# A decoder layer on eight cores: the sample's first norm and projection put into the loop's first pass, the third block's tokens given tiles of their own

## What was changed

- The sample's first norm, transposes and input projection leave the prologue for the loop's pass b = 1, on PE, ACT and in the bank ring; its window sums and state products on DVE move there too, and its small loads and stores on SyncE follow.
- The token tiles of block 2 (n = 8 to 11) have buffers of their own, slots 4 to 7 (`xh`), at the place of `w_in`'s first four staging tiles. They are loaded before block 0's `u_out`. The sample becomes token tile 12 instead of 8.
- `T8s` moves to the upper half of `w_out`'s place, so `w_out`'s load is issued after the copy to `T8m`, not before it.
- On ACT, the copies of block 0's projection precede two scalings of block 1, block 2's squares and two scalings precede block 1's copies, and block 0's squares come before the sines.
- POOL's 1/rms of the first norm takes two tiles in one instruction.
- In the pass b = 1, DVE's first residual add comes before the window sums of block 2, behind the sample's part.

```diff
-    T8s = sb("T8s", [128, T8, 2 * NQ, 16], BF16, H0)
+    xh = [sb("xh%d" % i, [128, D], F32, H0 + 4096 * i) for i in range(4)]
...
+    T8s = sb("T8s", [128, T8, 2 * NQ, 16], BF16, o_ + 8192)
...
-    SAMP1 = 8
-    t1 = lambda b, t: 4 * b + t + (1 if b >= 2 else 0)
+    SAMP1 = 12
+    t1 = lambda b, t: 4 * b + t + (1 if b >= 3 else 0)
...
-    X1SLOT = (0, 1, 2, 3, 0, 1, 2, 3, 0, 1, 2, 3, 0, 1, 0, 2, 3)
-    x1t = lambda n: (x1 + x1b)[X1SLOT[n]]
+    X1SLOT = (0, 1, 2, 3, 0, 1, 2, 3, 4, 5, 6, 7, 0, 1, 2, 3, 0)
+    x1t = lambda n: (x1 + x1b + xh)[X1SLOT[n]]
...
# SyncE
             before1 = x1before(n)
+            if 8 <= n < 12:
+                e.wait_ge(s_wic, n - 7)
...
-        for n in range(4, 8):
+        for n in range(4, 12):
             x1_load(n)
         u_out(0)
         u_in(0)
...
-        x1_load(8)
-        x1_load(9)
-        e.wait_ge(s_g, 2)
-        e.dma_start(out=g2B[:], in_=g2b_d).then_inc(s_g2b, 16)
-        e.dma_start(out=pst[:], in_=pstl_d).then_inc(s_pst, 16)
-        e.dma_start(out=h0[:], in_=h0_d).then_inc(s_h0, 16)
-        for n in range(10, 13):
+        for n in range(12, 16):
             x1_load(n)
         u_out(1)
...
         u_in(1)
-        e.wait_ge(s_sie, 1)
-        for x in range(8):
-            e.dma_start(out=uS8[112:128, x, :, :], in_=uTs[16 * x:16 * x + 16, :, :]).then_inc(s_us8, 16)
-        x1_load(13)
-        x1_load(14)
+        e.dma_start(out=g2B[:], in_=g2b_d).then_inc(s_g2b, 16)
+        e.wait_ge(s_xn1, 12)
+        e.dma_start(out=pst[:], in_=pstl_d).then_inc(s_pst, 16)
+        e.dma_start(out=h0[:], in_=h0_d).then_inc(s_h0, 16)
         y_out(0)
         y_in(0)
-        x1_load(15)
         x1_load(16)
...
             if b < last:
                 u_out(b + 1)
+            if b == 1:
+                e.wait_ge(s_sie, 1)
+                for x in range(8):
+                    e.dma_start(out=uS8[112:128, x, :, :], in_=uTs[16 * x:16 * x + 16, :, :]).then_inc(s_us8, 16)
...
# TensorE (the lines taken out ahead of block 2's norm1_tr stand now in the loop)
             if b >= 2:
                 norm2_tr(b - 2)
+            if b == 1:
+                e.wait_ge(s_xn1, SAMP1 + 1)
+                transposes(("tr1", "s"), xn1[SAMP1 % 2], NS, s_tr1)
+                e.wait_ge(s_te1, SAMP1 + 1)
+                take(("i", "s"))
+                for m in range(8):
+                    for k in range(8):
+                        ins = e.matmul(rb(("i", "s"))[:, m * NS:(m + 1) * NS], lhsT=w_in[:, k, m * 128:(m + 1) * 128], rhs=hTs[:, k, :], start=(k == 0), stop=(k == 7))
+                ins.then_inc(s_si)
...
# ScalarE
         for n in range(4, 8):
             square1(n)
+        evac_in(0, range(8))
         normed1(4)
         normed1(5)
-        evac_in(0, range(8))
...
-        square1(SAMP1)
-        normed1(SAMP1)
-        evac_in(1, range(4))
-        evac_in(1, range(4, 8))
-        e.wait_ge(s_tr1, SAMP1 + 1)
...
+        for n in range(8, 12):
+            square1(n)
+        normed1(8)
+        normed1(9)
+        evac_in(1, range(8))
         evac_tr1(2, 0)
-        normed1(n2 + 2)
+        normed1(10)
         evac_tr1(2, 1)
-        normed1(n2 + 3)
+        normed1(11)
         evac_tr1(2, 2)
         evac_tr1(2, 3)
         evac_pool(0)
+        square1(SAMP1)
         gelu_y(0)
+        normed1(SAMP1)
...
# VectorE
             if b == 0:
+                pool_sums(1)
+                pool_less(1)
+                continue
+            if b == 1:
 
                 e.wait_ge(s_pst, 16)
...
-                pool_sums(1)
-                pool_less(1)
-                continue
+                xadd(b - 1, 0)
             if b < last:
                 pool_sums(b + 1)
-            xadd(b - 1, 0)
+            if b > 1:
+                xadd(b - 1, 0)
...
# GpSimd
-        for n in range(4, 8):
-            inv1(n)
+        for n in range(4, 12, 2):
+            inv1(n, 2)
+
+        e.wait_ge(s_t8, 16 * T8)
+        e.tensor_copy(out=T8m[:], in_=T8s[:].rearrange("p j g h -> p g j h")).then_inc(s_t8m)
+        e.wait_ge(s_t8m, 1)
         e.wait_ge(s_kmm, 1)
         e.dma_start(out=w_out[:], in_=k3(w_out_d)).then_inc(s_wout, 16)
-
-        e.wait_ge(s_t8, 16 * T8)
-        e.tensor_copy(out=T8m[:], in_=T8s[:].rearrange("p j g h -> p g j h")).then_inc(s_t8m)
         halo(1)
-        for n in range(SAMP1, t1(3, 0)):
-            inv1(n)
+        inv1(SAMP1)
```

More of the change, by code:

```diff
@@ L226, in build_program @@
     s_stg = [sem("stg%d" % i) for i in range(8)]
-    s_x1 = [sem("x1_%d" % i) for i in range(4)]
+    s_x1 = [sem("x1_%d" % i) for i in range(8)]
     s_dk, s_um, s_u8, s_us8, s_kz, s_kdo, s_t8, s_ym, s_ygu = (sem(n) for n in ("dk", "um", "u8", "us8", "kz", "kdo", "t8", "ym", "ygu"))
@@ L307, in build_program @@
     turns_in(1, range(8))
-    turn(("tr1", "s"), s_te1, SAMP1 + 1)
-    turn(("i", "s"), s_sie, 2)
     turns_tr1(2, range(4))
@@ L317, in build_program @@
             turns_in(b + 1, range(4, 8))
+        if b == 1:
+            turn(("tr1", "s"), s_te1, SAMP1 + 1)
+            turn(("i", "s"), s_sie, 2)
         if b >= 2:
@@ L450, in _ @@
         u_in(1)
-        e.wait_ge(s_sie, 1)
-        for x in range(8):
-            e.dma_start(out=uS8[112:128, x, :, :], in_=uTs[16 * x:16 * x + 16, :, :]).then_inc(s_us8, 16)
-        x1_load(13)
-        x1_load(14)
+        e.dma_start(out=g2B[:], in_=g2b_d).then_inc(s_g2b, 16)
+        e.wait_ge(s_xn1, 12)
+        e.dma_start(out=pst[:], in_=pstl_d).then_inc(s_pst, 16)
+        e.dma_start(out=h0[:], in_=h0_d).then_inc(s_h0, 16)
         y_out(0)
         y_in(0)
-        x1_load(15)
         x1_load(16)
-        e.dma_start(out=spo_d, in_=pst_d[:, 1:15, :]).then_inc(s_out, 16)
-        e.dma_start(out=sco_d, in_=cst_d[:, 1, :]).then_inc(s_out, 16)
-        outs += 2
         for b in range(1, NBLK):
@@ L473, in _ @@
             if b == 1:
+                e.dma_start(out=spo_d, in_=pst_d[:, 1:15, :]).then_inc(s_out, 16)
+                e.dma_start(out=sco_d, in_=cst_d[:, 1, :]).then_inc(s_out, 16)
+                outs += 2
                 e.wait_ge(s_shn, 1)
@@ L677, in _ @@
         within_chunks(0)
[L679 to L686, removed]
         for t in range(4):
@@ L912, in _ @@
         e.activation(out=PRm[:], in_=lrn[:], func=AF.Exp).then_inc(s_ex)
-        square1(0)
-        square1(1)
+        for n in range(4):
+            square1(n)
         e.wait_ge(s_ang, 1)
@@ L918, in _ @@
         e.activation(out=cos9[:], in_=abs9[:], func=AF.Sin, scale=-1.0, bias=V(V_HP)).then_inc(s_sin)
-        square1(2)
-        square1(3)
         cast_w_in(0)
@@ L997, in _ @@
                 normed1(n3)
-                normed1(n3 + 1)
             if b < last:
@@ L1003, in _ @@
                     evac_tr2(b - 2, t)
+            if b == 1:
+                e.wait_ge(s_tr1, SAMP1 + 1)
+                e.activation(out=hTs[:], in_=rb(("tr1", "s")).bitcast(BF16).rearrange("p (k n) -> p k n", k=8)[:, :, 0:NS], func=AF.Copy).then_inc(s_te1)
+                normed1(n3 + 1)
+                e.wait_ge(s_si, 1)
+                src = rb(("i", "s"))[:, 0:8 * NS].rearrange("p (m n) -> p m n", m=8)
+                e.activation(out=uTs[:], in_=src[:, 0:4, :], func=AF.Copy).then_inc(s_sie)
+                e.activation(out=vS[:], in_=src[:, 4:8, :], func=AF.Copy).then_inc(s_sie)
             if b + 2 <= last:
@@ L1412, in _, with inv_rms, inv1 @@
         k3 = lambda a: a.rearrange("(k p) n -> p k n", p=128)
-        def inv_rms(c, r, done_sq, count, half, done):
+        def inv_rms(c, r, done_sq, count, half, done, m=1):
             e.wait_ge(done_sq, count)
-            e.tensor_scalar(out=stae[0:r, c:c + 1], in0=stat[0:r, c:c + 1], scalar1=EPS, scalar2=None, op0=ALU.add).then_inc(half)
+            e.tensor_scalar(out=stae[0:r, c:c + m], in0=stat[0:r, c:c + m], scalar1=EPS, scalar2=None, op0=ALU.add).then_inc(half, m)
             e.wait_ge(half, count)
-            e.tensor_tensor(out=rstd[0:r, c:c + 1], in0=stae[0:r, c:c + 1], in1=mhalf[0:r, 0:1], op=ALU.pow).then_inc(done)
-        def inv1(n):
-            inv_rms(n, x1rows(n), s_sq1, n + 1, s_ra1, s_rs1)
+            e.tensor_tensor(out=rstd[0:r, c:c + m], in0=stae[0:r, c:c + m], in1=mhalf[0:r, 0:1].broadcast_to([r, m]), op=ALU.pow).then_inc(done, m)
+        def inv1(n, m=1):
+            inv_rms(n, x1rows(n), s_sq1, n + m, s_ra1, s_rs1, m)
         e.dma_start(out=identb[:], in_=ident_d).then_inc(s_idb, 16)
@@ L1429, in _ @@
         e.memset(uS8[:].rearrange("p a b c -> p (a b c)").bitcast(F32), 0.0).then_inc(s_zero)
+        e.wait_ge(s_zero, 1)
+        inv1(0, 2)
+        inv1(2, 2)
         t8 = sm[:, 11, :]
@@ L1445, in _ @@
         e.wait_ge(s_ptab, 6)
-        e.wait_ge(s_zero, 1)
-        for n in range(4):
-            inv1(n)
         e.wait_ge(s_dk, 16)
@@ L1486, in _ @@
             if b + 2 <= last:
-                for t in range(4):
-                    inv1(t1(b + 2, t))
+                inv1(t1(b + 2, 0), 2)
```

(1 more changed line is left out.)

## The computation

```python
def _layer(x, h0_re, h0_im, pool_buf, conv_buf, n_past, ...):
    h = _rmsnorm(x, norm_mix_g)                  # "first norm"
    proj = h @ w_in                              # 1024 x 1024, "input projection"
    u, v = proj[..., :D_S5], proj[..., D_S5:]
    y_s5, new_re, new_im = _s5_mixer(u, ...)     # scan over time, C h + D u, gelu, gate
    y_pool, new_pool = _pool_mixer(v, ...)       # means over windows 2, 4, 8, 16, linear map
    x = x + jnp.concatenate([y_s5, y_pool], axis=-1) @ w_out
    h = _rmsnorm(x, norm_ffn_g)
    y_ffn, new_conv = _conv_ffn(h, conv_buf, w_up, conv_w, conv_b, w_down)
    x = x + y_ffn
    return x, new_re, new_im, new_pool, new_conv
# afterwards y = _rmsnorm(x, norm_final_g)
```

## Where the time went without the edit

| what | value |
|---|---|
| time, median of 3 runs | 791.72 us (791.5 to 792.76) |
| profiled execution, its own time | 787.71 us |
| its span, slowest core | 786.6 us (cores 781.0 to 786.6) |
| PE busy | 670.8 us, 85% |
| DVE busy | 503.1 us, 64% |
| ACT busy | 322.3 us, 41% |
| POOL busy | 219.2 us, 28% |

### One profiled run, no edit

The page is one execution under the profiler, slowest core; times in us unless marked ns, Lnnn a source line. Parts: engine busy times, 40 slices in busy tenths (PEclk is TensorE's granted clock), DMA queues, the critical chain, the costliest instruction groups (busy, mean ns, idle before and its releaser), DMA issues.

```text
span 786.6 us, 11975 instructions; the slowest of 8 cores (781.0 to 786.6 us)
## 1 busy us (share of the span) xinstructions
PE 670.8 (85%) x4397; PEld 326.5 (42%) x4464; DVE 503.1 (64%) x461; ACT 322.3 (41%) x420; POOL 219.2 (28%) x218
## 2 busy tenths in 40 slices
PE   0466167977867889899999999999999999999995
PEld 0234044534434344444444444444444444444442
DVE  5998935958969656577777777776767742222222
ACT  4874266723343453444544454445444221111111
POOL 6780420011020213154354443433333210000000
PEclk9986676989887999999999999999999999999999
DMA  8638753327054442065335252121210443333220
GB/s 254 221 47 145 238 182 111 129 96 237 33 159 141 149 151 108 1 107 104 59 65 97 54 89 47 30 52 27 49 32 1 146 156 107 107 107 111 92 96 30
DMA packets 35226, 81.97 MB, mean 104 GB/s; under 512 B 4960, under 2 KB 15056, under 8 KB 35136
## 3 DMA queue, kind: packets, MB, share of 16 engines
q1 hardware_dynamic: 26592, 61.11, 23.3%
q0 software_dynamic: 8576, 20.09, 15.1%
HBM read 79.12 MB, written 22.96 MB: 130 GB/s over the span
## 4 chain that ended last, share of the span: by engine, by line
PE 71%; DVE 8%; issue 5%; ACT 4%; DMA 4%; POOL 4%; SPq 1%; DVEq 0%; ACTq 0%; POOLq 0%
PE ps L773 38%; PE ps L812 20%; PE ps L630 6%; PE ps L559 2%; POOL sb_rstd L1419 1%; DMA kd<-sb_KB 1%; DMA sb_T8s<-kd 1%; PE ps L618 1%; DVE sb_hM L1247 1%; DVE sb_x L1215 1%; POOL sb_stae L1417 1%; PE ps L541 1%; DMA sb_s5p<-s5p 1%; POOL sb_tred L1442 1%; DMA sb_yg<-ym 1%
## 5 line engine op out<-in xcount | busy, mean ns | idle before, releaser
L773 PE MATMUL ps<-sb_h,sb_w_up 128*128 128x512 bf16 x1372 | 312.9, 379 | 5.8 <-DVE sb_cvt L1239 3.6
L1038 ACT ACTIVATE sb_cvt<-ps,sb_vecs 128x1024 f32<-128x1024 f32 (+1 forms) x88 | 105.9, 1203 | 167.3 <-PE ps L775 90.6
L1237 DVE SCALAR_TENSOR_TENSOR sb_cvt<-ps,sb_vecs,sb_cvt 128x1023 f32<-128x1023 f32 (+1 forms) x88 | 112.8, 1282 | 84.3 <-ACT sb_cvt L1038 84.3
L773 PEld LDWEIGHTS ps<-sb_h,sb_w_up 128*128 128x128 bf16 x1408 | 112.7, 97 | 129.4 <-issue 5.1
L1509 POOL TENSOR_TENSOR sb_actT<-sb_cvt 128x1024 bf16<-128x1024 f32 (+1 forms) x44 | 103.6, 2354 | 205.5 <-DVE sb_cvt L1239 186.2
L812 PE MATMUL ps<-sb_w_dn,sb_actT 128*128 128x512 bf16 x689 | 151.2, 379 | 0.9 <-issue 0.2
L1239 DVE SCALAR_TENSOR_TENSOR sb_cvt<-ps,sb_vecs,sb_cvt 128x1022 f32<-128x1022 f32 x88 | 112.8, 1282 | 9.2
L812 PEld LDWEIGHTS ps<-sb_w_dn,sb_actT 128*128 128x128 bf16 x704 | 68.8, 98 | 83.1 <-issue 0.4
L1417 POOL TENSOR_SCALAR sb_stae<-sb_stat 128x1 f32<-128x1 f32 (+1 forms) x51 | 21.4, 420 | 287.4 <-ACT sb_yo L1073 142.7
L1073 ACT ACTIVATE sb_yo<-sb_xd 128x1024 f32<-128x1024 f32 (+1 forms) x17 | 18.0, 1057 | 129.9 <-DVE sb_xd L1403 129.9
L559 PE MATMUL ps<-sb_hT,sb_w_in 128*128 128x512 bf16 x186 | 47.6, 418 | 22.8 <-ACT sb_uJ L858 15.8
(11 more groups left out here) (215 smaller groups left out, 618.5 us busy)
## 6 DMA issues: line engine op xcount, KB each, us to landing
sb_x<-x SPq DMA_DIRECT2D x24, 512.0 KB, 7.3
sb_w_up<-w_up POOLq DMA_DIRECT2D x22, 512.0 KB, 5.1
x<-sb_x SPq DMA_DIRECT2D x16, 512.0 KB, 3.0
sb_xd<-x SPq DMA_DIRECT2D x16, 512.0 KB, 4.0
y<-sb_yo SPq DMA_DIRECT2D x16, 512.0 KB, 2.9
sb_w_dn<-w_down POOLq DMA_DIRECT2D x22, 256.0 KB, 6.5
sb_x1b<-x SPq DMA_DIRECT2D x8, 512.0 KB, 7.5
sb_stg<-w_in SPq DMA_DIRECT2D x8, 512.0 KB, 13.4
```

The costliest lines, as they stand in the source:

```text
L773: ins = e.matmul(o[:, i * 512:(i + 1) * 512], lhsT=w, rhs=h2[2 * u + i][:, k, 0:512], start=(k == 0), stop=(k == 7))
L1038: e.activation(out=cvt[:, n % 2, gv, 0:1024 - c0], in_=bank(2 * pair(h), 2)[:, c0:1024], func=AF.Identity, scale=cw(ch, 2), bias=cb(ch)).t ...
L1237: STT(out=c1, in0=p1, scalar=cw(ch, 1), in1=c1, op0=ALU.mult, op1=ALU.add).then_inc(o.up(s_v))
```

## Forecast, written ahead of the run

The prediction took a chain of waits in the prologue, not one engine's work, to bound the stretch that changes. Its terms, -22.5 + 3.1 + 1 - 2 = -20.4 us, gave 771 us, range 764 to 779.

## Timing with the edit

Faster: a run takes 3.7% less time than it did.

The changed kernel takes 762.91 us (median of 4 runs, 761.92 to 763.32), the kernel before 791.72 us beside it (median of 3 runs, 791.5 to 792.76): ratio 0.9631, 95% interval 0.9612 to 0.965, a gain of 29.2 us. All medians and ratios here are of runs in the chip's fast state; runs in which the cores of a die showed a lower granted clock, like one of the kernel before at 903.78 us, are left out. In the third and last set, on one chip with the kernel before, the ratio was 0.9683 (0.9656 to 0.9709), a gain of 25.0 us.

What follows compares the result with a forecast made beforehand.

Steps and rivals of the forecast that it cites:

- block 1's scan 22.5 us earlier: Prologue: VectorE's idle time before block 1's scan shrinks by 19.4 us and the sample's products leave, 3.1 us more.
- ScalarE's wait for the sample's tokens goes because the sample goes: Prologue, ScalarE: the 17.81 us idle gives way to block 2's squares and scalings on early-loaded tokens; copies begin near 75.
- keeps that table off the path: Prologue: moving `w_out`'s load behind `T8m` takes it away from the small transfers `T8m` waits for; no size given.
- VectorE is nearly the bound afterwards, with 2 us of idle time: Before block 1's scan: VectorE's 21.4 us of idle time goes but for some 2 us, 19.4 us saved.
- the pass b = 1 gets 2.1 us longer: Loop's first pass: sample adds 3.1 us on VectorE, perhaps 1 on TensorE and ScalarE; earlier residual add saves about 2.
- The strongest way to the other side: SyncE's queue delays block 0's gelu store, early loads crowd small transfers, sample's piece costs: 794 us; chance of slower 0.03.

## Review

### Why the direction was right and the size was not

**The main cause.** The kernel is faster because engines wait less; they are busy for nearly as long as before. On the mean of the eight cores' traces the span fell by 23.6 us: 21.0 ahead of block 1's scan, 2.3 in the loop's first pass (b = 1, from scan to scan), 0.3 afterwards. Three things made the 21.0 us. In the kernel before, `w_out`'s load behind the `T8m` copy alone began block 1's scan 7.4 us earlier, ScalarE's copies of block 1 ahead of the sample's norm alone 7.5, both together 11.7. In the changed kernel, with block 2's tokens loaded late, the scan came 8.1 us later. The 2.3 us are the difference of a cost and a gain: with the window sums put back ahead of the first residual add, the pass took 5.4 us more. The parts overlap and don't simply add.

**Forecast: block 1's scan 22.5 us earlier, since the copies of its projection no longer stand behind the sample on ScalarE.** Right in size: 21.0 on the mean, 22.1 between the two slowest cores. The path was right, but not all of it: these copies begin at 71.40 us instead of 95.03 (75 was forecast), and TensorE's wait of 15.76 us inside the projection is gone. Both the price of `w_out`'s load, next, and the cause of VectorE's last wait, after it, were missed.

**Forecast: ScalarE's wait for the sample's tokens goes because the sample goes.** Only in part. ScalarE waited 17.81 us for 64 KB because the 2 MB load of `w_out`, issued 1.4 us before the write of the table `kd`, stretched that write to 10.1 us, and the loads of `T8s` and the sample's tokens stood behind it in SyncE's queue. With `w_out`'s load moved alone the write took 3.6 us, ScalarE's wait was 7.24 us and the whole kernel 1.05% faster, with the sample still in its old place. The forecast had this move only as something that "keeps that table off the path", without a price. And with the whole change but block 2's tokens loaded late, the kernel took 775.42 us, about what the kernel before took (775.83 us, on another chip) with the load and the copies moved and the sample left in the prologue: moving the sample's work brought nothing that shows without the early tokens.

**Forecast: VectorE is nearly the bound afterwards, with 2 us of idle time.** Wrong in the cause, close in the sum. Ahead of block 1's scan VectorE waits 6.24 us on the slowest core and 0 to 5.46 on the others, 2.8 on the mean, so the nearness to 2 is luck. It waits for TensorE, which has waited 11.23 us for block 1's `u` from `um`, the buffer in DRAM through which it passes: `w_out`'s load, now issued at 75.8, and four token loads of 512 KB run into block 1's passage through DRAM. Timeline of SP, the changed kernel, then the kernel before; then windows of the changed kernel (stretch, length, busy us of PE, PEld, DVE, ACT, POOL, granted clock, DMA share, GB/s):

```profile
73.53 6.03 SPq L395 DMA_DIRECT2D um<-sb_uJ  x8
79.72 4.45 SPq L384 DMA_DIRECT2D sb_x<-x  x4
95.56 0.33 SPq L401 DMA_DIRECT2D sb_u<-um  x1
```

```profile
97.10 6.34 SPq L390 DMA_DIRECT2D um<-sb_uJ  x8
103.60 2.38 SPq L379 DMA_DIRECT2D sb_x<-x  x4
107.22 0.33 SPq L396 DMA_DIRECT2D sb_u<-um  x1
```

```profile
80.00:95.00 15.00, 7.25 (x141) 5.40 (x138) 14.27 (x12) 9.35 (x13) 2.68 (x2) 0.68 1.04 188
95.00:105.00 10.00, 0.00 (x0) 0.02 (x1) 5.55 (x7) 6.42 (x10) 1.18 (x3) 0.50 1.00 304
```

The DMA engines are full for 25 us while PE is idle for the last ten. The last write to `um` was issued by 79.6, and the load that waits for it goes out at 95.56, 16.0 us later. In the kernel before, with the same four token loads behind the write but `w_out`'s load long landed, it went out 3.8 us later (103.4 to 107.22). So the collision was moved from a place where it alone was worth 7.4 us to one where it holds VectorE for up to 6.2. That `w_out`'s load is the larger part of it is read from these two traces; moving that load alone in the changed kernel was not tried. Where block 2's tokens were loaded late, it was issued at 89.25, took 29.9 us to land, and the small stores of block 0's gelu to DRAM, issued from 105.60 on, fell into that time; TensorE then waited 6.61 us for the gelu to come back.

**Forecast: the pass b = 1 gets 2.1 us longer (3.1 for VectorE, 1 for the other engines, 2 back from the order).** This step failed: it got 2.3 us shorter. With the window sums ahead of the residual add as before, and the sample in the pass, it took 58.3 us against 55.2 before, so the sample costs about 3.1 us, near the 4.1 of the forecast. The order is what was mis-sized: 5.4 us, not 2. The forecast counted part of one wait of 5.64 us, TensorE's ahead of the second tile's output projection. All of it but 0.47 us went, and the matmuls behind it ran faster, 7.07 us instead of 9.21 for the same 31, because the granted clock stayed at 1.00 (2.4 GHz) instead of 0.76, a mix of 1.2 and 2.4 GHz. All eight cores show it: waits of 5.33 to 5.96 us and then 8.64 to 9.21 us of matmuls before, 0.46 to 0.69 and then 7.07 afterwards. The Trainium skill, "TensorE: Matmul & The Clock Gate", section "Part 1: The HAM clock gate", says that the throttled clock is the default and activity releases it; the trace agrees, with 0.76 behind the wait and 1.00 without it.

Part of this was paid again later in the pass, on three of the eight cores. Timeline of PE, the last tile's output projection, the kernel before, then the changed kernel:

```profile
172.79 3.40 PE L630 MATMUL ps<-sb_w_out,sb_hM 128*128 128x512 bf16 x15 [0.16 <-issue]
```

```profile
146.80 5.09 PE L631 MATMUL ps<-sb_w_out,sb_hM 128*128 128x512 bf16 x15 [0.31 <-issue]
```

The granted clock is 1.00 in the first and 0.67 in the second, behind the same small matmuls; why it fell there is open.

**The strongest way to the other side: SyncE's one queue holds up the store of block 0's gelu, all the gain is given back, 794 us.** It didn't come. That store did wait, but for `um`'s write and the gelu, and was issued at 98.27 instead of 125.57.

**The sum.** Traces: -21.0 - 2.3 - 0.3 (the pass b = 2 and the rest) = -23.6 us, against -20.4 forecast: 1.5 us less than forecast ahead of block 1's scan, 4.4 more in the pass. The first set of timed runs gave 29.2, a later one 25.0. So 3 us of the miss are the kernel's, and the rest lies in the kernel before, whose profiled execution took 787.7 where its timed runs took 791.5 to 792.8. The forecast subtracted from 791.7 what it had read in a trace of 787.7, and its range of 764 to 779 was bounded below without that scatter. The scatter is that of one or two late cores: over twelve later runs of the kernel before, the mean of the eight cores moved by 2.3 us and the slowest core by 7.8.

### What to carry to other kernels

When an engine waits for a small transfer, look at what else is in flight and what stands ahead of it in the issuing queue: a 2 MB load of `w_out` that nobody needed for another 90 us (issued at 61.1, first used at 150.9) set the pace of a 128 KB write, and through it of a table, of a sample's tokens and of three engines. Price the removal of a TensorE wait as the wait plus the slower matmuls behind it, by a stretch of the same matmuls at each granted clock. And before a gain read in a trace is subtracted from a timed median, compare the profiled execution with the timed runs: if they differ by 4 us, the range must hold that too. Look at the spans of the single cores as well as at the slowest: their mean moved far less from run to run.

### What the runs showed of the hardware that was not expected

The write of 128 KB from SBUF to DRAM took 1.8 us from issue to the next dependent issue in the changed kernel (1.8 to 1.9 on the eight cores), 3.6 us in the kernel before with `w_out`'s load moved (3.4 to 3.7), and 10.1 us with that load in flight (8.7 to 11.6). The 3.6 us may hold a smaller collision: there a load of 512 KB (`u` of block 0, issued at 62.06) goes out 0.5 us before the write, in the changed kernel 7.3 us before it; no run separates the two. The 2 MB load itself took 18.0 to 20.7 us to land on the eight cores of the kernel before, and 19.8 to 28.8 in the changed kernel, where it meets block 1's passage and four token loads; on most cores both sides of the collision pay.
